# A state-space, pooling and expert backbone in fp32: the front of the kernel put in another order on all engines

## The chip, the cores and the metric

One core of one Trainium2 chip. The metric is the device time of one execution in microseconds, the median of three runs. The engines are TensorE (PE, with its weight loads as PEld), VectorE (DVE), ScalarE (ACT), GpSimd (POOL) and SyncE (SP), which only issues transfers. ACT and POOL issue transfers too.

## The reference

Two layers over 256 latent tokens and 256 context tokens of width 1024, batch 1, all in fp32. Cut to what matters here:

```python
m = silu(cond) @ ada_w[i] + ada_b[i]            # 1024 x 6144 per layer: shift, scale, gate, twice
u = rms_norm(h) * (1 + scale) + shift
# layer 0: 64 groups of 16 channels, 64 complex states, both directions, over context and latent
y = d * u + sum over directions of Re(h @ C),  h = scan of (B_bar u, lam_bar)
z = gelu(y);  out = z * sigmoid(z @ glu_w + glu_b)
h = h + gate * out
h = h + gate_f * (silu(a @ w_gate) * (a @ w_up)) @ w_down     # a = modulated norm of h, D_FF 2816
# layer 1: pooling mixer, then top-2 of 8 experts of width 3584, then the final norm
```

The modulation weights `ada_w` of both layers are 48 MB. The front of the kernel is the modulation, the state-space mixer and its gate; the dense channel mixer and the experts behind it stream the rest of the weights and are not touched.

## The kernel before, in words

Each engine runs one program written out by hand; semaphores order them. A *unit* is one 1 MB piece of `ada_w` (128 rows by 2048 columns) and four products with the two conditions as stationary operand; eight units fill one sum `n` of six, which ends with a bias product and `ada_sum`. ACT then copies the row (`mod_evac(n)`), and POOL loads the bias (`bias_in(n)`) and stores the row to memory (`mod_out(n)`). SP loads units in the order of `ADA_IN`, which names a place for each; a place is loaded again once the unit before it in that place was used (`ada_used`). `r0` and `r1` are the two slots of a ring, the other names are places whose tables live only for a time; `w0` to `w3` lie where weight pieces 2 to 5 of the dense mixer come later.

The mixer works on chunks of 8 positions. It goes so:

1. PE transposes x and context times the inverse norms (L877, `x_transpose`), ACT evicts them (`xn_evac`), and units 0 to 7 give shift and scale by channel (`mod_transpose`, `mod_channels`). ACT applies them (`modulate`, L551), and the tiles go to memory (`u_out`) and come back transposed (`U_in`).
2. VectorE makes table E in 8 blocks b of 5 passes (L1267 to L1277). PE transposes them (`E_transpose`, L897), ACT evicts them (`E_evac`). The blocks share one buffer, so VectorE waits for PE, and PE for ACT.
3. `e_matmul(b)` (L909) multiplies block b with the tokens; `e_evac(b)` evicts it. VectorE makes tables V and G (L1281 to L1316).
4. `kernels(b)` (L926) gives the in-chunk kernels T, which ACT evicts (`kernels_evac`), POOL sums and stores in two halves (`t_out`); `toeplitz_in(p)` (L586, ACT's queue, 8 transfers each) loads them as four tables into two buffers. VectorE scans the states over the chunks (L1323 to L1354), and `start_states` (L612) copies them.
5. `inside(b)` (L941) multiplies tokens with the tables, `from_states` (L952) adds the states. ACT applies gelu (L618, `y_gelu`), writes z to memory in rows (L623) and reads it back (L679) as `z_tok`; PE transposes it (L994), ACT evicts zT (L689), and PE makes the gate's four products (L1005), with three units behind each.
6. VectorE adds the bias to the gate, ACT takes the sigmoid (L694), VectorE multiplies and adds to the stream, ACT squares and takes the root, VectorE normalizes (L1391, L1392), PE transposes, and the dense mixer begins (L1024). Its operands are split in a high and a low part: ACT makes w_hi (L668), VectorE w_lo (L1401) and x_lo (L1411). Six rows for this (biases, gates, the norm's gain) are broadcast by ACT's queue (L510, semaphore `rows_a`), and VectorE's first operation on them is L1368.

Of the kernel before, what the change touches and what calls it, by code (L numbers as in the profile page):

```python
# [24 lines left out]
P = 128  # L25
# [25 lines left out]
def build(nc, x_in, ctx_in, cond_in, ada_w, ada_b, norm_mix, norm_ffn, norm_final,  # L51
# [14 lines left out]
    with ctx:  # L66
# [91 lines left out]
        def adab(n):  # L158

            return at((5760, k_off + 2048, k_off + 2048, 21056, 21056, 21056)[n], 512, of=s5_mem)  # L160
# [3 lines left out]
        ADA_IN = ("e0 e1 r0 r1 x0 x1 x2 x3  e0 e1 r0 r1  r0 r1 r0 r1 r0 r1 r0 r1 r0 r1  a0 a1 r0 r1 a0 a1 r0 r1"  # L164
                  "  w0 w3 w1 w2 a0 a1 r0 r1  w0 w3 w1 w2 w0 w3 w1 w2 w0 w3").split()
# [5 lines left out]
        def ada_loads(u):  # L171

            return ADA_IN[:u + 1].count(ADA_IN[u])

# [92 lines left out]
        def _(sp):  # L267
# [14 lines left out]
            def ada_load(first, last):  # L282

                for u in range(first, last):
                    l, r, k = u // (3 * KT), u // KT % 3, u % KT
                    slot = ADA_IN[u]
                    if ada_before(u):
                        sp.wait_ge(S("ada_used"), ada_before(u))
                    elif slot in ("a0", "a1"):
                        sp.wait_ge(S("tk_done"), 8)  # L290
                        sp.wait_ge(S("t_out"), 128)
                    elif slot in ("w0", "w3"):
                        sp.wait_ge(S("y_done"), 2)
                    elif slot in ("w1", "w2"):
                        sp.wait_ge(S("z_out"), 128)
                    sp.dma_start(ada_ring(u), ada_w[l, k * P:(k + 1) * P, r * 2048:(r + 1) * 2048]).then_inc(ada_full[slot], 16)
# [6 lines left out]
            for k in range(KT):  # L303
                sp.wait_ge(S("u_mod"), 2 * (k + 1))
                sp.dma_start(u_d[k * 8:(k + 1) * 8].rearrange("g h b a -> (g h) (b a)"), xnT[:, k]).then_inc(S(f"u_out{k // 4}"), 16)
# [5 lines left out]
            ada_load(KT + 4, 30)  # L311
# [58 lines left out]
        def _(pool):  # L370
            def bias_in(n):
# [3 lines left out]
                elif n == 3:  # L375
                    pool.wait_ge(S("y_done"), 2)
                else:
                    pool.wait_ge(S("ada_sum"), n)
                l, r = n // 3, n % 3
# [27 lines left out]
            bias_in(1)  # L407
            pool.wait_ge(S("d_in"), 16)
# [11 lines left out]
            bias_in(2)  # L420
            for b in range(4, 8):
                kernels_sum(b)
            kernels_to_dram(1)
            mod_out(2)
            for n in range(3, 6):
                bias_in(n)
                mod_out(n)
# [52 lines left out]
        def _(act):  # L480
# [42 lines left out]
            def xn_evac():  # L523

                for k in range(KT):
# [20 lines left out]
            def modulate(first, last):  # L546

                for k in range(first, last):
                    for s in range(2):
                        v = xnT[:, k].rearrange("p (b s a) -> p b s a", b=CH, s=2)[:, :, s]  # L550
                        nc.scalar.activation(v, v, ACT.Identity, bias=mod_shift[:, k, 1 - s:2 - s],  # L551
                                             scale=mod_scale[:, k, 1 - s:2 - s]).then_inc(S("u_mod"), 1)

# [59 lines left out]

            def y_gelu(h):
# [5 lines left out]
                act.wait_ge(S("z_ready"), 2 * (h + 1))  # L620
                for q in range(4):
                    c0 = (h * HG + q * BG) * GW
                    act.dma_start(z_d.rearrange("(b a) c -> a b c", b=CH)[:, :, c0:c0 + BG * GW],  # L623
                                  y_sb[32 * q:32 * q + 32, h]).then_inc(S("z_out"), 16)
# [35 lines left out]
            y_gelu(0)  # L660
            y_gelu(1)

# [15 lines left out]
            for t in range(TT):  # L678
                act.dma_start(z_tok[:, t], z_d[t * P:(t + 1) * P, :]).then_inc(S("z_in"), 16)  # L679
# [7 lines left out]
            for j in range(4):  # L687
                act.wait_ge(S("zt_done"), j + 1)
                nc.scalar.activation(zT[:, 2 * j:2 * j + 2], psum(2 + j % 2, 2, SEQ), ACT.Copy).then_inc(S("zt_out"), 1)  # L689
            mod_evac(4)  # L690
            for j in range(4):
                act.wait_ge(S("gate_in"), j + 1)
                v = u_tok.rearrange("p t (c n) -> p (t c) n", c=2)[:, j]
                nc.scalar.activation(v, v, ACT.Sigmoid).then_inc(S("sigm"), 1)  # L694
            act.wait_ge(S("glu_pe"), 4)
            squares(hlat, u_tok, small[:, 8:10], "sq1", "h1")
            act.wait_ge(S("ms1"), 1)
            nc.scalar.activation(small[:, 8:10], small[:, 8:10], ACT.Sqrt).then_inc(S("rt1"), 1)
            act.wait_ge(S("ada_used"), 38)
            ffn_high("gate", 0)  # L700
            ffn_high("up", 0)
            mod_evac(5)
# [136 lines left out]
        def _(pe):  # L839
# [121 lines left out]
            E_transpose(0)  # L961
            E_transpose(1)
            E_transpose(2)
            ada(8, 9)
            E_transpose(3)
            ada(9, 10)
            E_transpose(4)
            ada(10, 11)
            E_transpose(5)
            ada(11, 12)  # L970
            E_transpose(6)
            E_transpose(7)
            for b in range(8):
# [23 lines left out]
            pe.wait_ge(S("z_in"), 32)  # L997
            transpose_rows(z_tok, "zt_done", "zt_out", 0, 2)
            pe.wait_ge(S("zt_out"), 4)
            pe.wait_ge(S("glu_in"), 16)  # L1000
            pe.wait_ge(S("z_ready"), 4)
            for j in range(4):
                t, c = j // 2, j % 2
                for k in range(KT):
                    ins = mm(bank[4 + j][:, :], zT[:, k, t * P:(t + 1) * P], glu_sb[:, k, c * 512:(c + 1) * 512],  # L1005
                             start=k == 0, stop=k == KT - 1)
                ins.then_inc(S("glu_pe"), 1)
                ada(32 + 3 * j, 35 + 3 * j)
            ada(44, ADA_UNITS)
# [175 lines left out]
        def _(dve):  # L1185
# [78 lines left out]
            dve.wait_ge(S("b_dif"), 1)  # L1264
            dve.wait_ge(S("W_out"), 2)
            for b in range(8):
                tt(K1, over(B_dif, b), by(pwE, 0, b), MUL)  # L1267
                if b:
                    dve.wait_ge(S("et_done"), 4 * b - 2)
                else:  # L1270
                    dve.wait_ge(S("b_nim"), 1)
                link(tt(E_re, over(B_nim, b), by(pwE, 1, b), MUL))
# [355 lines left out]
```

## Time and profile before

| | |
|---|---|
| three runs | 1617.78 us median (1615.14 to 1620.29) |
| profiled execution | 1616.94 us, span 1615.3 us, granted clock 0.916 |
| busy in the span | PE 1409.3 (87%), PEld 1148.3 (71%), DVE 1149.5 (71%), ACT 909.6 (56%), POOL 59.1 (4%) |
| transfers | 493 MB, mean 305 GB/s |

The profile shows one execution. The page divides the span in 40 slices of 40 us; times in the views are microseconds from the span's start. A row of a timeline gives start, duration, engine, line of the kernel, operation, output and input, how many such instructions were merged, and in brackets the idle time before it with what ended it. SPq and ACTq are the transfers that SP and ACT issue. The granted clock of TensorE is a share of full speed: 1.00 is 2.4 GHz, 0.50 is 1.2 GHz.

### The profile page before, as it was taken

How to read it: one execution, taken by the hardware profiler on the slowest of the kernel's cores; microseconds unless marked ns; L12 is line 12 of the kernel's file. 1: busy time of each engine (PE TensorE's matmuls, PEld its weight loads, DVE VectorE, ACT ScalarE, POOL GpSimd, SP SyncE). 2: the span in 40 equal slices, each digit the busy share in tenths (PEclk: the TensorE clock that was granted, in tenths of full speed). 3: DMA queues.
4: the chain of work that ended last, by engine and by line, in shares of the span. 5: the costliest groups of instructions: out<-in, count | busy, mean ns of one | idle time of the engine just before them, and what ended most of it. 6: DMA issues, size and time to landing. Idle time of an engine off the chain costs nothing.

```text
span 1615.3 us, 19637 instructions
## 1 busy us (share of the span) xinstructions
PE 1409.3 (87%) x8150; PEld 1148.3 (71%) x8150; DVE 1149.5 (71%) x935; ACT 909.6 (56%) x770; POOL 59.1 (4%) x98
## 2 busy tenths in 40 slices
PE   4689555969999555999999999999999999999991
PEld 3378244349999444888888888888888888888881
DVE  7885920056454352889888888888888888889883
ACT  4555140144433132676777767767777678677761
POOL 0001401010000001000000000000000000000001
PEclk9755877979999776999999999999999999999996
DMA  8922988999555123999999999999999999999972
GB/s 343 178 57 90 231 227 312 398 368 412 185 190 199 51 97 130 388 366 374 405 365 371 405 367 373 397 377 374 388 387 371 392 377 380 385 372 384 378 271 93
DMA packets 96657, 493.13 MB, mean 305 GB/s; under 512 B 20096, under 2 KB 31616, under 8 KB 43056
## 3 DMA queue, kind: packets, MB, share of 16 engines
q1 hardware_dynamic: 75472, 453.44, 74.1%
q10 hardware_dynamic: 13904, 16.26, 3.8%
q0 software_dynamic: 7184, 22.08, 3.7%
q8 instruction: 67, 1.10, 0.3%
q14 instruction: 30, 0.25, 0.0%
HBM read 471.85 MB, written 19.90 MB: 304 GB/s over the span
## 4 chain that ended last, share of the span: by engine, by line
PE 82%; DVE 7%; DMA 5%; ACT 2%; issue 1%; ACTq 1%; POOL 0%; SPq 0%; DVEq 0%; POOLq 0%
PE bank L1116 13%; PE bank L1120 13%; PE bank L1117 13%; PE bank L1143 6%; PE bank L1144 6%; PE bank L1148 6%; PE bank L909 3%; PE bank L1024 3%; PE bank L1025 3%; PE bank L1029 3%; PE bank L855 2%; PE bank L1005 2%; DMA s_mem<-ada_w 2%; PE bank L1128 1%; PE bank L1051 1%
## 5 line engine op out<-in xcount | busy, mean ns | idle before, releaser
L1401 DVE TENSOR_TENSOR w_lo<-weight_ring,w_hi 128x2048 fp32r<-128x2048 f32 x369 | 824.2, 2286 | 76.8 <-ACT w_hi L668 76.1
L668 ACT ACTIVATE w_hi<-weight_ring 128x2048 fp32r<-128x2048 f32 x369 | 685.6, 1914 | 56.6 <-PE bank L1148 53.8
L1116 PE MATMUL bank<-w_hi,x_hi 128*128 128x512 f32 x896 | 355.4, 397 | 1.4 <-DVE x_lo L1521 1.4
L1117 PE MATMUL bank<-w_hi,x_lo 128*128 128x512 f32 x896 | 350.1, 391 | 0.0
L1120 PE MATMUL bank<-w_lo,x_hi 128*128 128x512 f32 x896 | 240.4, 390 | 1.2 <-DVE w_lo L1401 1.2
L1120 PEld LDWEIGHTS bank<-w_lo,x_hi 128*128 128x128 f32 x896 | 168.7, 188 | 37.0 <-DVE w_lo L1401 1.7
L1116 PEld LDWEIGHTS bank<-w_hi,x_hi 128*128 128x128 f32 x896 | 168.9, 188 | 35.8 <-DVE x_lo L1521 1.8
L1117 PEld LDWEIGHTS bank<-w_hi,x_lo 128*128 128x128 f32 x896 | 169.0, 189 | 33.6
L1143 PE MATMUL bank<-w_hi,h_hi 128*128 128x512 f32 x448 | 175.1, 391 | 1.4 <-DVE h_lo L1516 1.4
L1144 PE MATMUL bank<-w_hi,h_lo 128*128 128x512 f32 x448 | 174.4, 389 | 0.0
L482 ACT ACTIVATE s_mem<-bank 128x512 f32<-128x512 f32 (+5 forms) x119 | 65.4, 603 | 144.9 <-PE bank L865 56.6
L782 ACT ACTIVATE late_mem<-bank 128x512 f32<-128x512 f32 x56 | 33.5, 598 | 189.1 <-PE bank L1120 189.1
L1148 PE MATMUL bank<-w_lo,h_hi 128*128 128x512 f32 x448 | 119.8, 389 | 0.0
L1143 PEld LDWEIGHTS bank<-w_hi,h_hi 128*128 128x128 f32 x448 | 84.1, 188 | 18.9 <-DVE h_lo L1516 1.6
L1148 PEld LDWEIGHTS bank<-w_lo,h_hi 128*128 128x128 f32 x448 | 84.1, 188 | 17.6
L1144 PEld LDWEIGHTS bank<-w_hi,h_lo 128*128 128x128 f32 x448 | 84.1, 188 | 17.2
L1024 PE MATMUL bank<-x_hi,w_hi 128*128 128x256 f32 x352 | 87.0, 286 | 1.4 <-DVE x_lo L1411 1.4
L1025 PE MATMUL bank<-x_lo,w_hi 128*128 128x256 f32 x352 | 86.8, 286 | 0.0
L855 PE MATMUL bank<-s_mem,common_mem 128*2 128x512 f32 x384 | 60.1, 691 | 23.6 <-DMA s_mem<-ada_w 22.8
L1516 DVE TENSOR_TENSOR h_lo<-bank,h_hi 128x512 fp32r<-128x512 f32 x56 | 38.7, 692 | 55.8 <-ACT h_hi L790 55.8
L1024 PEld LDWEIGHTS bank<-x_hi,w_hi 128*128 128x128 f32 x352 | 68.7, 195 | 2.2 <-DVE x_lo L1411 1.8
L1025 PEld LDWEIGHTS bank<-x_lo,w_hi 128*128 128x128 f32 x352 | 68.7, 195 | 0.3
(241 smaller groups left out, 1223.5 us busy)
## 6 DMA issues: line engine op xcount, KB each, us to landing
weight_ring<-e_gate SPq DMA_DIRECT2D x112, 1024.0 KB, 7.2
weight_ring<-e_up SPq DMA_DIRECT2D x112, 1024.0 KB, 8.0
weight_ring<-e_down SPq DMA_DIRECT2D x112, 1024.0 KB, 7.1
s_mem<-ada_w SPq DMA_DIRECT2D x48, 1024.0 KB, 9.4
weight_ring<-w_gate SPq DMA_DIRECT2D x11, 1024.0 KB, 5.0
weight_ring<-w_up SPq DMA_DIRECT2D x11, 1024.0 KB, 6.7
weight_ring<-w_down SPq DMA_DIRECT2D x11, 1024.0 KB, 5.1
expert_rows<-late_mem POOLq DMA_DIRECT2D x1, 8192.0 KB, 56.3
```

What stands on the lines that cost most here:

```text
L482: nc.scalar.activation(dst, src, ACT.Copy).then_inc(S(name), n)
L668: nc.scalar.activation(w_hi[:, u % NPIECE], ring[:, u % NSLOT], ACT.Copy).then_inc(S("high"), 1)
L855: ins = mm(bank[n % 2][32 * q:32 * q + 2, :], cs[:, 1, k], ada_ring(u)[:, q * 512:(q + 1) * 512], start=k == 0, stop=False, tile_position= ...
L1024: mm(dst[f], wh[:, k, F[f]], x_hi[:, k], start=f == 0 and k == 0, stop=False)
L1025: mm(dst[f], wh[:, k, F[f]], x_lo[:, k], start=False, stop=False)
L1116: mm(dst, x_hi[:, 4 * half + k, 0:P], wh[:, k], start=half == 0 and k == 0, stop=False)
L1117: mm(dst, x_lo[:, 4 * half + k, 0:P], wh[:, k], start=False, stop=False)
L1120: ins = mm(dst, x_hi[:, 4 * half + k, 0:P], wl[:, k], start=False, stop=half == 1 and k == 3)
L1143: mm(bank[4 + h][:, :], h_hi[:, 2 * half + f], wh[:, f, cols], start=c == 0 and half == 0 and f == 0, stop=False)
L1144: mm(bank[4 + h][:, :], h_lo[:, 2 * half + f], wh[:, f, cols], start=False, stop=False)
L1148: ins = mm(bank[4 + h][:, :], h_hi[:, 2 * half + f], wl[:, f, h * 512:h * 512 + 512], start=False, stop=c == NF1 - 1 and half == 1 and f == 1)
L1401: tt(w_lo[:, u % NPIECE], ring[:, u % NSLOT], w_hi[:, u % NPIECE].bitcast(F32), SUB).then_inc(S("low"), 1)
```

## The change

In all five programs the front's work is put in another order; what is computed stays.

- PE: units 0 and 1 go ahead of the x transposes, `E_transpose(0)` stands between units 4 and 5, `e_matmul(0)` ahead of `E_transpose(7)`. One unit stands behind each of chunk products 1 to 7 (units 12 to 18), and one behind each `kernels(b)` (20 to 27). In `inside`, blocks 0 and 4 have none (28 to 33 behind the others).
- zT: PE transposes gelu's output `y_sb` directly, in two halves (`z_transpose(h)`), and ACT evicts it (`zT_evac(h)`). z still goes to memory and back, for the product with the gate. The gate's products are made by token halves t (`glu`), the first in two parts.
- VectorE: the small table work (L1281 to L1296) goes ahead of table E. Gate, sum and norm are done by token halves (`glu_half`), each with its own square and root on ACT. x_lo is made ahead of the first two w_lo.
- Transfers: the `u_out` stores go from SP to ACT's queue. Ring places, due loads and bias loads follow the new order; weight pieces 2 to 5 each wait for the last unit in their place and no longer for all units.

```diff
-        ADA_IN = ("e0 e1 r0 r1 x0 x1 x2 x3  e0 e1 r0 r1  r0 r1 r0 r1 r0 r1 r0 r1 r0 r1  a0 a1 r0 r1 a0 a1 r0 r1"
-                  "  w0 w3 w1 w2 a0 a1 r0 r1  w0 w3 w1 w2 w0 w3 w1 w2 w0 w3").split()
+        ADA_IN = ("e0 e1 r0 r1 x0 x1 x2 x3  e0 e1 r0 r1  r0 r1 r0 r1 r0 r1 r0 r1 r0 r1 r0 r1 r0 r1 r0 r1"
+                  "  r0 r1 a0 a1 r0 r1  a0 a1 r0 r1 w0 w3 w1 w2 r0 r1 w0 w3 w1 w2").split()
+        RING_SLOT = ("", "", "w0", "w1", "w2", "w3")
@@ SP
             ada_load(KT, KT + 4)
-            for k in range(KT):
-                sp.wait_ge(S("u_mod"), 2 * (k + 1))
-                sp.dma_start(u_d[k * 8:(k + 1) * 8]..., xnT[:, k])
...
-            ada_load(KT + 4, 30)
+            ada_load(KT + 4, 34)
-                elif u == 2:
-                    sp.wait_ge(S("ada_used"), ADA_UNITS)
+                elif RING_SLOT[u]:
+                    sp.wait_ge(S("ada_used"), ada_last(RING_SLOT[u]))
-            ada_load(30, 38)
+            ada_load(34, 40)
...
-            ada_load(38, ADA_UNITS)
-            sp.wait_ge(S("z_out"), 128)
-            sp.wait_ge(S("z_in"), 32)
+            ada_load(40, ADA_UNITS)
+            for t in range(TT):
+                sp.wait_ge(S(f"z_in{t}"), 16)
@@ ACT
+            def zT_evac(h):
+                for i in range(2):
+                    act.wait_ge(S("zt_done"), 2 * h + i + 1)
+                    nc.scalar.activation(zT[:, 4 * h:4 * h + 4]..., psum(2 + i, 4, 4, NCH)..., ACT.Copy).then_inc(S("zt_out"), 1)
+            xn_evac(0, 2)
             act.wait_ge(S("b_dif"), 1)
...
+            xn_evac(2, 4)
             act.wait_ge(S("pow_ready"), 1)
             powers_out(pwE, Npow[:, 1:CH + 1, 0], "W_out")
-            xn_evac()
+            xn_evac(4, KT)
+            E_evac(0)
             mod_evac(0)
             mod_channels()
-            modulate(0, 2)
-            E_evac(0)
-            modulate(2, 4)
             E_evac(1)
+            modulate(0, 4)
+            E_evac(2)
             modulate(4, KT)
-            for b in range(2, 8):
+            for b in range(3, 7):
                 E_evac(b)
+            e_evac(0)
+            E_evac(7)
+            e_evac(1)
+            e_evac(2)
...
             kernels_evac(7)
+            mod_evac(2)
             start_states(1, 0, 1)
             toeplitz_in(1)
-            mod_evac(2)
...
             y_gelu(0)
+            z_rows_out(0)
             y_gelu(1)
+            zT_evac(0)
+            z_rows_out(1)
+            zT_evac(1)
...
+            glu_half(0)
+            act.wait_ge(S("ada_used"), ada_last("a1"))
             ffn_high("gate", 0)
             ffn_high("up", 0)
+            mod_evac(4)
+            glu_half(1)
             mod_evac(5)
@@ PE
+            ada(0, 2)
             x_transpose()
-            ada(0, 8)
+            ada(2, 5)
+            E_transpose(0)
+            ada(5, 8)
             mod_transpose()
...
+            for b in range(3, 7):
+                E_transpose(b)
+                ada(5 + b, 6 + b)
+            e_matmul(0)
             E_transpose(7)
-            for b in range(8):
+            for b in range(1, 8):
                 e_matmul(b)
-                if b % 4 == 3:
-                    ada(12 + b // 4, 13 + b // 4)
+                ada(11 + b, 12 + b)
+            ada(19, 20)
             for b in range(8):
                 kernels(b)
-                ada(14 + b, 15 + b)
+                ada(20 + b, 21 + b)
+            u = 28
             for b in range(8):
                 inside(b)
-                ada(22 + b, 23 + b)
+                if b % 4:
+                    ada(u, u + 1)
+                    u += 1
             from_states(0)
             from_states(1)
-            ada(30, 32)
...
+            ada(34, 36)
+            z_transpose(0)
+            pe.wait_ge(S("zt_out"), 2)
+            pe.wait_ge(S("glu_in"), 16)
+            glu(0, 0, 4)
+            z_transpose(1)
+            ada(36, 38)
             pe.wait_ge(S("zt_out"), 4)
...
+            glu(0, 4, KT)
+            ada(38, 40)
+            glu(1, 0, KT)
+            ada(40, ADA_UNITS)
@@ DVE
+            def glu_half(t):
+                for j in (2 * t, 2 * t + 1):
+                    dve.wait_ge(S("glu_pe"), j + 1)
+                    link(tt(uq[:, j], bank[4 + j][:, :], half(bd[:, 0], j), ADD))
+                    dve.sem_inc(S("gate_in"), 1)
...
+                    link(tt(zq[:, j], zq[:, j], half(bd[:, 1], j), MUL))
+                    dve.wait_ge(S("sigm"), j + 1)
+                    link(tt(uq[:, j], uq[:, j], zq[:, j], MUL))
+                    link(tt(hq[:, j], hq[:, j], uq[:, j], ADD))
+                dve.sem_inc(S("h1"), 1)
+                col = small[:, 8 + t:9 + t]
+                dve.wait_ge(S("sq1"), t + 1)
+                ts(col, col, 1.0 / D, EPS, MUL, ADD).then_inc(S("ms1"), 1)
+                dve.wait_ge(S("rt1"), t + 1)
+                link(V.reciprocal(col, col))
+                link(stt(u_tok[:, t], hlat[:, t], col, bd[:, 2], MUL, MUL))
+                link(tt(u_tok[:, t], u_tok[:, t], bd[:, 4], ADD))
+                dve.sem_inc(S("u1_ready"), 1)
```

## Rows read from the trace of the kernel before

**Rows 1.** The chain of waits over the front: start us, us, what held it.

```profile
100.26 20.71 PE bank L909 x96
...
122.78 27.50 PE bank L909 x128
...
220.42 10.05 DMA common_mem<-kernel_scratch
...
241.87 7.08 PE bank L952 x246
...
261.74 1.09 ACT s_mem L618 x2
...
264.72 6.27 DMA z_scratch<-s_mem
...
281.76 3.73 PE bank L994 x16
...
286.17 7.13 PE bank L1005 x16
...
333.22 1.15 ACT late_mem L494 x2
...
349.92 0.58 PE bank L1024
```

**Rows 2.** Windows of 3 us: PE busy (instructions), granted clock, DMA share, GB/s.

```profile
87.00:90.00 3.00, 1.72 (x11) 0.55 0.64 265
...
150.00:153.00 3.00, 3.00 (x50) 0.50 0.02 5
...
156.00:159.00 3.00, 3.00 (x112) 1.00 0.68 191
```

**Rows 3.** Timeline of VectorE in the front.

```profile
43.64 1.22 DVE L1272 TENSOR_TENSOR s_mem<-s_mem 128x1024 f32<-128x1024 f32 x1 [8.99 <-PE bank L897]
...
87.49 1.23 DVE L1277 TENSOR_TENSOR s_mem<-s_mem 128x1024 f32<-128x1024 f32 x1
...
214.61 0.29 DVE L1354 TENSOR_TENSOR s_mem<-s_mem 128x128 f32<-128x128 f32 x1
303.01 1.23 DVE L1368 SCALAR_TENSOR_TENSOR late_mem<-late_mem 128x1024 f32<-128x1024 f32 x1 [88.11 <-DMA late_mem<-mod_scratch]
...
324.28 0.68 DVE L1378 TENSOR_TENSOR late_mem<-late_mem 128x512 f32<-128x512 f32 x1
...
336.12 1.28 DVE L1391 SCALAR_TENSOR_TENSOR late_mem<-common_mem,late_mem 128x1024 f32<-128x1024 f32 x1
...
341.39 4.49 DVE L1401 TENSOR_TENSOR w_lo<-weight_ring,w_hi 128x2048 fp32r<-128x2048 f32 x2
```

**Rows 4.** Timeline of PE: a unit, and the bias rows of a sum.

```profile
202.13 1.89 PE L855 MATMUL bank<-s_mem,common_mem 128*2 128x512 f32 x8 [10.93 <-DMA s_mem<-ada_w]
...
271.63 1.88 PE L865 MATMUL bank<-s_mem,common_mem 2*2 2x512 f32 x8
```

**Rows 5.** Timeline of ScalarE and of the transfers that it issues.

```profile
50.24 2.06 ACT L551 ACTIVATE s_mem<-s_mem 128x256 f32<-128x256 f32 x4
...
177.55 0.63 ACT L482 ACTIVATE s_mem<-bank 128x256 f32<-128x256 f32 x2 [10.39 <-DMA kernel_scratch<-s_mem]
...
178.73 5.75 ACTq L586 DMA_DIRECT2D common_mem<-kernel_scratch  x6
...
209.12 11.77 ACTq L586 DMA_DIRECT2D common_mem<-kernel_scratch  x8
...
229.43 8.83 ACT L612 ACTIVATE s_mem<-s_mem 64x768 f32<-64x768 f32 x8 [1.13 <-issue]
...
334.39 1.28 ACT L698 ACT_TABLE_LOAD   x1
...
335.79 3.69 ACT L668 ACTIVATE w_hi<-weight_ring 128x2048 fp32r<-128x2048 f32 x2
```

**Rows 6.** Timeline of the transfers that SP issues.

```profile
261.73 12.24 SPq L296 DMA_DIRECT2D s_mem<-ada_w  x8
```

More of the change, by code:

```diff
@@ L173, in ada_loads, with ada_last @@
             return ADA_IN[:u + 1].count(ADA_IN[u])
+        def ada_last(slot):
+            return max(u for u in range(len(ADA_IN)) if ADA_IN[u] == slot) + 1
         def ada_before(u):
@@ L374, in bias_in @@
                     pool.wait_ge(S("et_done"), 32)
-                elif n == 3:
-                    pool.wait_ge(S("y_done"), 2)
                 else:
                     pool.wait_ge(S("ada_sum"), n)
+                if n == 3:
+                    pool.wait_ge(S("T_ready"), 8)
+                if n == 4:
+                    pool.wait_ge(S("y_done"), 2)
                 l, r = n // 3, n % 3
@@ L407, in _ @@
             bias_in(1)
+            bias_in(2)
             pool.wait_ge(S("d_in"), 16)
@@ L419, in _ @@
             mod_out(1)
-            bias_in(2)
             for b in range(4, 8):
@@ L423, in _ @@
             kernels_to_dram(1)
+            bias_in(3)
             mod_out(2)
-            for n in range(3, 6):
-                bias_in(n)
-                mod_out(n)
+            bias_in(4)
+            mod_out(3)
+            bias_in(5)
+            mod_out(4)
+            mod_out(5)
             zeros = xT[:, 0:4].rearrange("p k n -> p (k n)")
@@ L521, in mod_evac, with xn_evac @@
                 copy(mod_sb(n), bank[n % 2][:, :], "mod_row")
-            def xn_evac():
-                for k in range(KT):
+            def xn_evac(first, last):
+                for k in range(first, last):
                     act.wait_ge(S("xn_pe"), k + 1)
@@ L552, in modulate @@
                                              scale=mod_scale[:, k, 1 - s:2 - s]).then_inc(S("u_mod"), 1)
+                for k in range(first, last):
+                    act.wait_ge(S("u_mod"), 2 * (k + 1))
+                    act.dma_start(u_d[k * 8:(k + 1) * 8].rearrange("g h b a -> (g h) (b a)"), xnT[:, k]).then_inc(S(f"u_out{k // 4}"), 16)
             def E_evac(b):
@@ L995, in transpose_rows, with z_transpose, glu @@
                     ins.then_inc(S(done), 1)
-            pe.wait_ge(S("z_in"), 32)
-            transpose_rows(z_tok, "zt_done", "zt_out", 0, 2)
-            pe.wait_ge(S("zt_out"), 4)
[L1000 to L1009, printed above, removed]
+            def z_transpose(h):
+                pe.wait_ge(S("z_ready"), 2 * (h + 1))
+                if h:
+                    pe.wait_ge(S("zt_out"), 2 * h)
+                for i in range(2):
+                    for b in range(4):
+                        ins = tr(psum(2 + i, 4, P)[:, b], y_sb[:, h, 4 * i + b], ident)
+                    ins.then_inc(S("zt_done"), 1)
+            def glu(t, first, last):
+                for c in range(2):
+                    for k in range(first, last):
+                        ins = mm(bank[4 + 2 * t + c][:, :], zT[:, k, t * P:(t + 1) * P], glu_sb[:, k, c * 512:(c + 1) * 512],
+                                 start=k == 0, stop=k == KT - 1)
+                    if last == KT:
+                        ins.then_inc(S("glu_pe"), 1)
+            ada(34, 36)
[5 more added lines that the diff above has]
+            ada(36, 38)
+            pe.wait_ge(S("zt_out"), 4)
+            glu(0, 4, KT)
+            ada(38, 40)
+            glu(1, 0, KT)
+            ada(40, ADA_UNITS)
             pe.wait_ge(S("u1_ready"), 2)
@@ L1262, in by @@
                 return table[:, j, b * BG:(b + 1) * BG].unsqueeze(3).to_broadcast([P, BG, CH, GW])
[L1264 to L1272, printed above, removed]
-                tt(E_re, E_re, K1, ADD).then_inc(S("E_re"), 1)
-                if b:
-                    dve.wait_ge(S("et_done"), 4 * b)
-                link(tt(E_im, over(B_re, b), by(pwE, 2, b), MUL))
-                tt(E_im, E_im, K1, SUB).then_inc(S("E_im"), 1)
-                dve.wait_ge(S("E_im"), b + 1)
             lr, li = tmp[:, 0], tmp[:, 1]
@@ L1296, in _ @@
             link(V.tensor_copy(tmp[:, 19], tmp[:, 10]))
+            dve.wait_ge(S("b_dif"), 1)
+            dve.wait_ge(S("W_out"), 2)
+            for b in range(8):
+                tt(K1, over(B_dif, b), by(pwE, 0, b), MUL)
+                if b:
+                    dve.wait_ge(S("et_done"), 4 * b - 2)
+                else:
+                    dve.wait_ge(S("b_nim"), 1)
+                link(tt(E_re, over(B_nim, b), by(pwE, 1, b), MUL))
+                tt(E_re, E_re, K1, ADD).then_inc(S("E_re"), 1)
+                if b:
+                    dve.wait_ge(S("et_done"), 4 * b)
+                link(tt(E_im, over(B_re, b), by(pwE, 2, b), MUL))
+                tt(E_im, E_im, K1, SUB).then_inc(S("E_im"), 1)
+                dve.wait_ge(S("E_im"), b + 1)
             shape = [P, CH, 2, GROUPS]
@@ L1393, in norm @@
                 dve.sem_inc(S(done), n)
-            norm(small[:, 8:10], 1, bd[:, 4], bd[:, 2], "u1_ready", 2)
             def low(u, n, loads=None):
@@ L1411, in _ @@
                 tt(x_lo[:, 2 * j:2 * j + 2], psum(j % 2, 2, SEQ), x_hi[:, 2 * j:2 * j + 2].bitcast(F32), SUB).then_inc(S("x_lo"), 1)
+            ffn_low("gate", 0)
+            ffn_low("up", 0)
             def ffn_h(c):
```

73 lines of the change are left out of this document (26 added, 47 removed).

## The prediction

> **What bounds the kernel now.** I read the page first: PE is busy 87% of the span, but in its 40 slices the first nine, up to about 360 us, are ragged for every engine, and behind them PE is full. All that the diff touches lies in that front, before the first dense product (L1024). So the time moves by what that start moves, 349.92 us in the chain of waits [rows 1], and everything behind it keeps its length. The kernel is as long as the front plus a tail that I leave alone.
>
> Then I read the chain of waits over the front in order of time. The reader is to see five stretches: VectorE making the chunk tables one after another up to 88.7 [rows 3]; PE multiplying chunks (L909) from 100.26 to 150.28, with unit 12 between 120.97 and 122.78 [rows 1]; the kernels and the two `inside` halves, where loads decide (a unit waited 10.93 us for its weights [rows 4], the kernel tables 10.05 us [rows 1]); from 241.87 the product with the states, the round trip of z through memory and the gate's products [rows 1]; and then VectorE and ScalarE in turn up to 349.92. I looked at the clock by windows because the chunk products take 6.9 us each (7 in 48.2): it is granted 0.50 there, the 1.2 GHz level, in all windows from 90 to 153, with PE busy without a gap from 102 on. It fell at about 87 while PE waited between transposes, and stood at 1.00 once kernels and units ran back to back at 156 [rows 2].
>
> **The change, part by part.** The sum is made against the profiled execution, 1616.94 us (span 1615.3, 1.64 around it), which lies 0.84 below the median of the three runs.
>
> *Tables first.* VectorE waited 8.99 us for PE in chunk 0 [rows 3], since its transposes stood behind units 0 to 7 and the channel rows. Now they stand behind unit 4. One chunk is five passes of 1.22 us, 6.05 a chunk. The small table work (L1281 to L1296, 3.3 us) goes ahead, where nothing waits for it, and so also leaves the stretch behind chunk 7. Starting near 31, eight chunks would end at 79.4. ScalarE stops them twice: E_evac(2) and E_evac(3) now stand behind four tiles of modulate each (twice the 2.06 of [rows 5], 4.1) and behind the `u_out` issues that leave SP. Stepping chunks 3 and 4 through, I get 2.4 us of stall each, end 84 instead of 88.7. PE's chunk product 0 fits in before chunk 7's transposes, but E_evac(7) stands behind e_evac(0). So chunk product 1 starts at about 88, not 100.26: 12 earlier. If the moved issues cost ScalarE nothing it is 14, and if they cost 0.5 us each on the path it is 10.
>
> *A unit behind each chunk product.* Between product 1 and product 7 stood one unit; now six (12 to 17), and the bias rows of unit 15. At the half level a unit is 1.89 and a bias 1.88 [rows 4]: 5 x 1.8 + 1.9 = 11 us more. Product 7 ends at 88 + 50 + 11 = 149 against 150.28. The 12 us are nearly spent, 1.3 remain; what they buy is five units less later. Units 18 and 19 then start the kernels at 152.6, half a microsecond late; GpSimd covers that, since the next gate is the first half of T reaching memory (177.55, a 10.39 us wait [rows 5]).
>
> *Kernels and inside.* No unit stands now between inside(0) and inside(1), so the 10.93 us wait is off the path. inside(0) and inside(1) end at 194 instead of 207. The third table load waits then for T's second half in memory, 197, and goes out at 197.6 in place of 209.12. Its issue took 11.8 and the load landed at 230.5 [rows 5, 1]. With the same durations it lands at 219, and with an issue as short as the first load's (six of its eight parts 5.75, so 7 [rows 5]) at 214; I take 217. The fourth load is next to be late: issued to about 218, with the eight state copies (8.83 [rows 5]) behind it on ScalarE, 227. VectorE's scan, done at 214.9 [rows 3], becomes 213.6 and is covered by that. So the product with the states starts at 228 (call it F), 14 earlier than 241.87. Bounds: 20 earlier with short issues all through, 3 earlier if loads and issue both stretch and only the unit's wait is partly won.
>
> *zT straight from gelu.* The product still ends at F + 19.9, where gelu starts [rows 1]. Units 34 and 35 (0.94 each at the full level, half of 1.89), eight transposes (half of 3.73) and two evictions bring the first gate product to F + 25; before, the transposes alone began at F + 39.9. Four half-products of 7.1, the other transposes, four units and a bias (1.0 full) end both gate halves at F + 59.6 instead of 81.8.
>
> *The rows become the bound.* VectorE's first operation there (L1368) needs six broadcast rows, which ScalarE asks for behind the readback of z. It ran at 303.01, 32.0 after z was in memory (264.72 + 6.27) [rows 1, 3]. z now goes out later: its second half stands behind zT_evac(0), 4.2 us, so it is in memory at F + 33.3. SP had put 8 units and two weight pieces in front of those rows from 261.73 [rows 6]; now the like is mostly out of the way and six units compete. So I take 27 instead of 32: rows at F + 60. Bounds: the 32 as measured, or rows that hide wholly behind the gate products.
>
> *Gate and norm by halves.* From the rows on: 1.2 for L1368; per quarter four passes of 0.72 [rows 3], 5.8 a half; square, root and reciprocal 2.9 (333.22 to 336.12 [rows 1, 3]); two norm passes 2.6 (half of 336.12 to 341.39 [rows 3]). A half is 11.4. Half 1 finds ScalarE in two weight copies (3.69), a row copy and a table load (1.28) [rows 5], 1.6 more. So both are done at F + 60 + 1.2 + 11.4 + 13.0 = F + 85.6. The step to the first dense product took 8.6 from 341.39, with two w_lo passes (4.49 [rows 3]) ahead of x_lo; they are now behind it, 5.9. Start at F + 91.5 against F + 108.05: 16.5 earlier.
>
> The table loads are the place where a rule speaks against this: sigmoid, root, sigmoid, root are two loads more. The row has the load at 334.39, 1.28 us long, and the root ran directly behind it [rows 5]. The Trainium skill (ScalarE: Activation LUTs, "Table sets: the hidden batching unit") tells one to group calls by set, and under "What ACT_TABLE_LOAD costs" gives about 2.66 us a switch, load and drain; by it the sum would be at most 2.8 us more. I stay with the row.
>
> **Sum.** 14 + 16.5 = 30.5 off 1616.94: 1586.4. I predict 1586. The tail costs nothing: weight pieces 2 to 5 can load once units 44 to 47 are used, and the large clearing write still starts a few microseconds before the dense products.
>
> **Rivals.**
> 1. The clock rises in the chunk stage. At 1.00 a chunk product would be 3.5 and a unit 0.9. From product 5 on (unit 15 and its bias are 3.7 us of long streams together) that is 3 x 3.4 + 2 x 0.9, 12 us: 1574. From product 1 on it is 7 x 3.4 + 6 x 0.9 + 1, 30, less what ScalarE's evictions and VectorE's G tables then hold, about 25: 1561. Against it: unit 12 in the same company, and unit 13 behind product 7, changed nothing [rows 2]. The Trainium skill (TensorE: Matmul & The Clock Gate, "Why this matters for your kernels") says that work without a pause brings the full clock; the trace disagrees for these products, 50 us at 0.50.
> 2. The rows hide. Then half 1 waits for the last gate product only: F + 59.6 + 2.9 + 2.9 + 2.6 + 5.9 = F + 74, 17.5 less: 1569.
> 3. The kernel tables stay late (F only 3 earlier): 1597. For it: each load's issue blocked ScalarE up to 11.8 us [rows 5].
> 4. Slower: units sit in the product chain in order, and 20 of them pass through two ring slots, each load asked only when the slot's last unit is used. One such wait cost 10.93 [rows 4]. If the 14 units 20 to 33 wait 2.2 us each on the path, the 30 are gone; beyond that it is slower, 1622 at 2.6. Against: the kernels stage has slack up to 177, and in `inside` loads of two more slots serve.
>
> **Chances.** Forecast 0.46 (its own range 1577 to 1595: half the bounds of F and of the rows), rival 1 0.21, rival 2 0.12, rival 3 0.14, rival 4 0.05, and 0.02 for several small losses that leave no change. A measurement tells 0.3% from no change, 5 us. Faster 0.93, same 0.02, slower 0.05. The range reaches to rival 3's end, with a little for its bounds, and down to the deeper half of rival 1: 1557 to 1602.
>
> **What would show it.** Right: chunk products from about 88 at 0.50; the third kernel-table load issued near 197; the first gate product 25 us behind the states' product; L1368 still waiting for a DMA, near F + 60; four table loads of 1.28 in the gate. Wrong: windows at 1.00 between 95 and 150 (rival 1), L1368 waiting for nothing, or PE waiting for `ada_w` between products. My weakest number is F: if the table loads' landing is set by other traffic, it moves by up to 11 us.

## The result and the profile after

The change took 1610.74 us (median of 20 runs, 1594.17 to 1616.66), the kernel before 1618.07 beside it (20 runs, 1611.77 to 1622.02): ratio 0.995, 95% interval 0.9929 to 0.997. It is faster by 0.5%, where 2% were forecast, and lies outside the range. The profiled execution took 1608.14 (span 1606.6). Its dense products start at 341.05 in place of 349.92 [rows 1], and what lies behind them keeps its length: 1606.6 - 341.05 is 1265.6, before it was 1265.4. So the question is where in the front 21.5 of the forecast 30.4 stayed.

The chain of waits of the changed kernel (start us, us, what held it), with the lines that answer to [rows 1]:

```profile
88.07 6.72 PE bank L942 x32
...
149.60 1.86 PE bank L888 x8
...
172.46 8.60 DMA kernel_scratch<-s_mem
...
194.82 7.24 DMA kernel_scratch<-s_mem
...
212.12 11.30 DMA common_mem<-kernel_scratch
...
235.85 5.88 PE bank L985 x205
241.74 2.12 issue
243.86 3.70 PE bank L985 x128
247.56 2.22 issue
249.78 3.70 PE bank L985 x128
253.48 2.77 issue
256.25 2.93 PE bank L985 x49
...
263.53 12.63 DMA z_scratch<-s_mem
...
279.81 28.66 DMA late_mem<-mod_scratch
...
308.49 1.24 DVE late_mem L1420
...
341.05 0.58 PE bank L1075
```

The chunk products go as forecast: product 1 at 88.07, product 7 ends at 149.60. From there the chain runs over transfers. With F the start of the product with the states (235.85, forecast 228), the product ends at F + 23.3 (forecast 19.9), z is in memory at F + 40.3 (33.3), the first operation that needs the broadcast rows runs at F + 72.6 (60). The gate's four products were done at 296.4, 12 earlier. The last row load alone holds the chain for 28.66. From the rows to the dense products it takes 32.6 (forecast 31.5).

While those six row loads were under way, 279.3 to 308.4, the queues of the changed kernel show this (packets, MB, share of the DMA engines; q1 holds SyncE's transfers, q10 ScalarE's):

```profile
q1 hardware_dynamic: 1205, 7.98, 65.7%
q10 hardware_dynamic: 1129, 4.10, 35.0%
```

The engines are full (101% between the two), but two thirds of the bytes are modulation weights and later pieces; q10 also carries the readback of z. SyncE's timeline in the same kernel shows what:

```profile
276.18 22.49 SPq L302 DMA_DIRECT2D s_mem<-ada_w  x8
298.76 0.39 SPq L340 DMA_DIRECT2D late_mem<-pool_w  x1
```

Units 40 to 47 were asked from 276.18, the rows from 277.10 (behind the readback of z): the arrival of z in memory (276.16) releases both. Most of what follows tests whether transfers took the gain.

### The profile page after: what moved, and what is told of

Same layout as the page of the kernel before. It is cut to its first block, busy times and chain, and to the rows that moved or that the text cites. A ratio compares the mean times of both kernels' runs of the same rounds, so it can differ in the third digit from the quotient of the medians.

```text
span 1606.6 us, 19653 instructions
## 1 busy us (share of the span) xinstructions
PE 1404.9 (87%) x8150; PEld 1140.4 (71%) x8150; DVE 1149.9 (72%) x937; ACT 912.0 (57%) x773; POOL 59.0 (4%) x98
## 4 chain that ended last, share of the span: by engine, by line
PE 80%; DVE 7%; DMA 6%; ACT 3%; issue 2%; ACTq 1%; POOL 1%; SPq 0%; DVEq 0%; POOLq 0%
PE bank L1167 13%; PE bank L1171 13%; PE bank L1168 13%; PE bank L1194 6%; PE bank L1195 6%; PE bank L1199 6%; PE bank L942 3%; PE bank L1075 3%; PE bank L1076 3%; PE bank L1080 3%; DMA late_mem<-mod_scratch 2%; PE bank L888 2%; PE bank L1179 1%; PE bank L1102 1%; PE bank L1103 1%
## 5 line engine op out<-in xcount | busy, mean ns | idle before, releaser
L489 ACT ACTIVATE s_mem<-bank 128x512 f32<-128x512 f32 (+5 forms) x119 | 65.1, 605 | 105.2 <-PE bank L942 33.4
```

Of the source, the lines that this page charges most:

```text
L489: nc.scalar.activation(dst, src, ACT.Copy).then_inc(S(name), n)
```

## The experiments

The kernel before ran beside each, at 1617.5 to 1619.9 (medians; experiment 9 has one execution of each kernel, 1623.35 before). Ratios are to it. Executions of one kernel differ in the clock granted over the chunk products (experiment 4), and most medians are of four; so the readings go by the traces, and by times from F where F moved.

**1. Later loads held back.** SyncE waits for the six rows before it asks for units 40 to 47.

```
+            sp.wait_ge(S("rows_a"), 96)
             ada_load(40, ADA_UNITS)
```

> The changed kernel, but SP holds units 40 to 47 (and the two small loads behind them) until the six rows have arrived. Theory traffic (the rows come late because SP's 1 MB pieces share the transfer engines with them): the rows arrive 12 to 15 us behind z instead of 32, VectorE's first operation on them moves from 308 to about 290, units 40 to 47 run behind it and end by about 315, the first dense product comes at about 323 instead of 341; 1590 to 1594. Theory order (the rows come late because ACT asks for them late, whatever else moves): the rows still need about 30 us, and the units behind them cost some us on top; 1610 to 1620.

Measured 1593.87, ratio 0.9848 (0.982 to 0.9876). The chain of this kernel:

```profile
241.06 5.88 PE bank L986 x205
...
283.89 11.55 DMA late_mem<-mod_scratch
...
304.69 13.89 DMA s_mem<-ada_w
318.63 1.89 PE bank L889 x8
...
329.01 0.58 PE bank L1076
```

The last row load holds the chain for 11.55 instead of 28.66, with nothing but its company removed. F is 5 later than the change's here (product 1 of the chunks began at 92.81, 4.7 later), and the dense products still start 12 earlier. The held units, last to arrive now, are the new bound (318.63).

**2. Rows asked early.** Four of the six rows stand behind the first z stores, two behind the second, the loads of SyncE as in the change. (The six old row loads further down go.)

```
             z_rows_out(0)
+            act.wait_ge(S("mod_out"), 128)
+            rows(bd[:, 0], glu_b, "rows_a")
...
             y_gelu(1)
             zT_evac(0)
             z_rows_out(1)
+            rows(bd[:, 4], mod_d[0:1, 3 * D:4 * D], "rows_a")
+            rows(bd[:, 5], mod_d[0:1, 5 * D:6 * D], "rows_a")
```

> The changed kernel, but four of the six rows are asked for when the first half of the product with the states is done (about 249) and the other two right behind the stores of z (about 265), not behind z's readback (277). Theory order: all six are there by about 285, the first dense product at about 320; 1587 to 1592. Theory traffic: the same bytes pass the same queue at the same third of the rate, so z's readback is now what comes last, at about 295 to 300; a gain of 5 to 10 us; 1600 to 1605.

Measured 1591.46, ratio 0.9843 (0.9811 to 0.9876). VectorE starts on the rows at 285.14, and TensorE's timeline shows who is last now:

```profile
314.31 1.04 PE L889 MATMUL bank<-s_mem,common_mem 128*2 128x512 f32 x8 [1.55 <-DMA s_mem<-ada_w]
...
322.54 0.58 PE L1076 MATMUL bank<-x_hi,w_hi 128*128 128x256 f32 x1 [1.41 <-DVE x_lo L1469]
```

Either way of freeing the rows is worth 17 to 19 against the change, and in both the last two modulation units become the bound.

**3. Units out of the kernels stage.** Units 20 to 23 all behind `kernels(3)`, to bring T's first half out earlier.

```
                 kernels(b)
-                ada(20 + b, 21 + b)
+                if b >= 3:
+                    ada(20 if b == 3 else 20 + b, 21 + b)
```

> The changed kernel, but units 20 to 23 stand behind kernels(3) instead of one behind each of kernels(0) to kernels(3). Theory ring (the product with the states starts 8 us later than I forecast because the units' loads, 1.4 to 1.8 us of wait each, hold the first half of T): T's first half reaches memory 3 to 4 us earlier, the product with the states starts 3 to 5 us earlier, and the time falls by the same; 1604 to 1608. Rival (T's way through GpSimd and memory is set by other transfers): no change in the start of the product with the states; 1609 to 1612.

Measured 1617.33, ratio 0.9998 (0.9982 to 1.0013): 6.6 slower than the change. Neither of its theories held. Its chain:

```profile
167.43 5.07 DMA s_mem<-ada_w
172.54 1.93 PE bank L888 x8
174.49 8.50 DMA s_mem<-ada_w
...
192.38 13.81 DMA common_mem<-kernel_scratch
...
246.83 5.88 PE bank L985 x205
```

The four units, each waiting for its own load in two slots, now stand one after another in front of kernels 4 to 7, and F is 11 later. One unit behind each kernel was the better order.

**4. Gate and norm whole.** No halves; zT and the rest as in the change, except that ScalarE's two weight copies then stand behind the whole gate and a row copy (`mod_evac(4)`) ahead of it.

> The changed kernel, but gate, sum and norm are done as before over both token halves with one square pair, one root and one norm, x_lo still ahead of w_lo. Theory late rows (the rows come after all four gate products, so halves overlap nothing and only pay the second root, its table loads and ACT's weight copies between): from the rows to the first dense product 27 us instead of 32.6; 1604 to 1606. Rival (the halves still save, since the two engines overlap): 3 to 6 us more; 1613 to 1617.

Measured 1603.48 (1590.76 to 1613.11), ratio 0.993 (0.9905 to 0.9955), an interval that overlaps the change's. What tells is the trace: rows (297.30) to dense start (323.94) is 26.6, against 32.6 by halves. When the rows come last, halves have nothing to lie beside, and in the order of the change they cost 6: ScalarE's weight copies, a row copy and a table load (318.9 to 324.3 in the change) stand between the two. Halves with the weight copies moved behind them were not tried beside late rows, so the 6 is not the price of halving alone. But the profiled execution also held a surprise, in its windows (PE busy and instructions, ..., granted clock, DMA share, GB/s):

```profile
90.00:100.00 10.00, 10.00 (x88) 8.14 (x87) 2.04 (x2) 9.43 (x14) 0.00 (x0) 1.00 0.55 179
100.00:110.00 10.00, 8.38 (x55) 5.01 (x57) 9.54 (x9) 8.89 (x13) 0.00 (x0) 0.78 0.39 138
```

The same stretch of the change, which has the same instructions there:

```profile
90.00:100.00 10.00, 10.00 (x48) 8.17 (x47) 1.94 (x2) 4.14 (x6) 0.63 (x2) 0.50 0.25 75
```

The clock stayed at the 2.4 GHz level through the first chunk products (3.7 each), F was 225.31, and this execution took 1590.76.

**5. Rows early and gate whole.** The edits of experiments 2 and 4 together.

> Rows asked early as in the second experiment and the gate, sum and norm whole as in the fourth. Theory A, halves cost only because the rows arrive after the gate products have ended: with the rows early there is a second pair of products (about 292 to 306) for the first half's gate and norm to lie beside, so taking the halves away leaves a whole chain of about 17.7 behind the last product (323.56 to 341.25 in the trace before), dense start about 10 later than with early rows alone, total 1598 to 1603. Theory B, halves cost some 7 whatever the rows do (more table loads and small instructions): total 1583 to 1587.

Measured 1596.98, ratio 0.9878 (0.9834 to 0.9922), 5.5 over experiment 2, with overlapping intervals. In the trace the last gate product ends at 300.2 and the dense products start 23.6 behind it (323.79); by halves it was 16.9 (305.7 to 322.54). So the direction of theory A is right: halves pay once the rows are early. The size of 10 was not reached. In absolute time the dense products start only 1.3 later, since this execution had part of the high clock (0.60 from 110 to 150) and F at 232.37 against 238.00. From the last gate product it is 6.7, since in experiment 2 the last units and not the halves came last: its second norm ended at 314.30, and with the 6.0 from there to the dense products of this run (317.79 to 323.79) halves alone would start them at 320.3, which is 9 less than whole (an estimate).

**6. The kernel before with early rows.** The same move of the six row loads, nothing else.

> The kernel before with only this: four of the six row loads asked between its two gelus, the last two behind the second. Theory A: before the change the gate products (ending at 323.6) set the dense stage's start and the rows (there by 303) did not, so nothing is to be had, 1614 to 1620; the slack that the early rows use was made by the change. Theory B: the early rows are worth their 20 to 25 by themselves, in any order of the front: 1593 to 1600.

Measured 1622.57, ratio 1.0026 (1.0009 to 1.0043): nothing gained, 4 lost. Its last gate product ends at 328.7; in the kernel before it was 323.65:

```profile
316.57 7.08 PE bank L1005 x16
```

There the rows were in use from 303.01 [rows 3], 20.6 earlier. The wait for the rows that cost the change its gain was no cost before.

**7. Less traffic behind kernels and inside.** Ten of the units 22 to 33 load 128 of 2048 columns.

> The change, with the loads of units 22 to 29, 32 and 33 cut to a sixteenth (128 of 2048 columns), which leaves out that part of the weights: same instructions, 9.4 MB less traffic between about 160 and 236. Theory A, the kernel tables' way through memory and TensorE's gaps there are slowed by these loads: the states' product starts 6 to 9 earlier (227 to 230 in place of 235.9), the second table store and the third table load come down from 7.2 and 11.3 towards 5 and 7, total about 1602 to 1604, since rows and z stores behind it stay as they are. Theory B, that way is paced by its own packets of a few hundred bytes and by what is ahead of it on ScalarE: the start moves by less than 2, total 1608 to 1612.

Measured 1596.32, ratio 0.985 (0.9814 to 0.9887), lower than either theory's total. The profiled execution took 1598.57, with the clock at 0.50 in the chunk stage as in the change's 1608.14. Its chain:

```profile
173.34 4.75 DMA kernel_scratch<-s_mem
...
191.79 6.15 DMA kernel_scratch<-s_mem
...
204.00 10.70 DMA common_mem<-kernel_scratch
...
227.09 5.89 PE bank L986 x205
...
253.37 12.98 DMA z_scratch<-s_mem
...
269.96 29.22 DMA late_mem<-mod_scratch
```

F is 227.09, 8.8 earlier, and about where the prediction had it. The stores of T fall from 8.60 and 7.24 to 4.75 and 6.15, and the third table load's issue from 10.0 (202.08 to 212.12) to 6.0; only its landing hardly moves. Behind F all stays: the dense products start at F + 104.7, in the change at F + 105.2.

**8. First gate and up weights last.** Experiment 2, with the second copy of zT ahead of the second z store, the first dense weights behind units 40 to 47, and ScalarE's copies of them behind the second gate half. SyncE's part:

```
-            sp.dma_start(at(P, 3, P), consts[:, 1:4]).then_inc(S("consts_in"), 16)
-            ffn_load("gate", 0)
-            ffn_load("up", 0)
             ada_load(40, ADA_UNITS)
+            sp.dma_start(at(P, 3, P), consts[:, 1:4]).then_inc(S("consts_in"), 16)
+            ffn_load("gate", 0)
+            ffn_load("up", 0)
```

> Rows early as in the second experiment, the second copy of z's transposes out of PSUM moved ahead of the second z store, the constants and first gate and up weights (2.2 MB) asked behind units 40 to 47, and their copies on ScalarE behind the second gate half. Theory A, what is left with early rows is the arrival of the last two units (314 in that trace) and behind them the modulation row: 2.2 MB at some 420 GB/s is 5.2, the gate products end some 8 earlier, dense start 317 to 319 in place of 322.5, total 1586 to 1588. Theory B, the first gate weights then arrive last and are the new bound: 1590 to 1595.

Measured 1587.09 (1584.01 to 1588.96), ratio 0.9802 (0.9776 to 0.9828), the fastest of all. With the clock at 0.50 and F at 236.22, 0.4 behind the change's, the dense products start at 316.87, 24.2 earlier. Which of the three moves is worth how much over experiment 2 was not separated; the last wait is still a load:

```profile
236.22 5.88 PE bank L986 x205
...
297.67 6.56 DMA s_mem<-ada_w
...
316.87 0.58 PE bank L1076
```

**9. The states' product without traffic.** SyncE asks for the gate weights, x and units 34 to 39 only when that product has ended.

```
+            sp.wait_ge(S("y_done"), 2)
             sp.dma_start(glu_sb[:, :], glu_v).then_inc(S("glu_in"), 16)
```

> The change, with SyncE holding the loads of the gate weights, x and units 34 to 39 until the product from the states has ended, so that the stretch of that product is free of traffic; everything behind it comes later, so the total is not what is looked at. Theory A, the three idle stretches of TensorE inside that product (2.1, 2.2 and 2.8 in the change's trace, 7.1 together) are its instructions arriving late through the DMA engines that the loads keep busy: they come down to 3 or less together, and the product ends some 18 to 20 behind its start in place of 23.3. Theory B, they belong to the instruction stream at these points whatever the traffic: 6 to 8 together, the product ends 22 to 24 behind its start.

One execution, 1618.58 beside 1623.35. Its chain has the product in one piece, 510 instructions with no idle time:

```profile
236.56 14.30 PE bank L986 x510
```

The product ends 14.3 behind its start, not 23.3, which is theory A and more than its 18 to 20. In the change three gaps of 2.12, 2.22 and 2.77 and a slower last piece (2.93 for 49 instructions, the clock at 0.61 from 255 to 259.2) came with the loads beside it. The last two gaps follow 128 instructions each, and queues named "instruction" move three packets from 236 to 251; this fits instructions arriving through the same DMA engines, which was not tried by itself.

**10. and 11. Smaller packets.** Each load of units 40 to 47 in four pieces of 512 columns: first as one transfer with a finer shape, then as four transfers (shown).

```
+                    for c in range(pieces):
+                        sp.dma_start(ada_ring(u)[:, c * n:(c + 1) * n],
+                                     ada_w[l, k * P:(k + 1) * P, r * 2048 + c * n:r * 2048 + (c + 1) * n]).then_inc(ada_full[slot], 16)
```

> The change, with each load of units 40 to 47 written as four pieces of 512 columns a partition (2 KB in place of 8 KB); bytes, order and waits stay. In the change's trace, while the six row loads were under way (279.3 to 308.4), the two queues sent nearly as many packets (1129 of rows, 1205 of SyncE), and the bytes went 4.1 MB to 8.0 MB because SyncE's packets are the larger ones. Theory A, the queues take turns by the packet: SyncE's packets then hold 2 KB, rows get some two thirds of the bytes, the six rows land in 14 to 18 in place of 28.7, and the total is 1598 to 1603. Theory B, the share goes by bytes or by transfers outstanding: rows 27 to 30 as before, total 1608 to 1614. Theory C, the pieces are joined again on the way to the queue and the packets stay as they were: nothing moves, and the run tells nothing.

> The change, with each of the loads of units 40 to 47 made as four transfers of 512 columns, so that the pieces cannot be joined again; bytes and order stay, SyncE issues 24 transfers more. Theory A, turns go by the packet: the packets of these loads fall to about 2 KB, the rows get half to two thirds of the bytes while they are under way, and the six land in 14 to 20 in place of 28.7; in an execution with the clock at 0.50 in the chunk stage the dense products start 8 to 13 earlier than in the change (328 to 333). Theory B, the share goes by the bytes that are outstanding: the rows take 27 to 30, the dense products start at 339 to 343 with that clock.

The finer shape measured 1603.49 (1593.97 to 1616.33), ratio 0.9919 (0.9873 to 0.9964), overlapping the change. In its queues SyncE's packets stayed large (1447 for 8.12 MB) and the rows took 29.41: theory C, it tells nothing of the share. Its profiled execution, 1593.97, again had the clock at 1.00 from 90 to 100. The four transfers measured 1595.80, ratio 0.9865 (0.9833 to 0.9898). While the rows load (285 to 303.2), the queues of this kernel show:

```profile
q10 hardware_dynamic: 1152, 4.19, 57.5%
q1 hardware_dynamic: 1473, 2.69, 41.8%
```

SyncE's packets are now 1.8 KB (2.69 MB over 1473) in place of 6.6, the rows have the larger part of the bytes, and the chain has the last row load at 15.62:

```profile
287.56 15.62 DMA late_mem<-mod_scratch
...
335.75 0.58 PE bank L1079
```

Same order, same bytes, same waits: the share went by the packet. The window above also holds stretches in which one queue had little to send; from 288 to 300, where both have work throughout, the packets are equal in number, so SyncE's queue was not short of work because of its more numerous issues:

```profile
q10 hardware_dynamic: 852, 3.12, 64.9%
q1 hardware_dynamic: 853, 1.55, 36.2%
```

F was 244.15 in this execution, 8 later than in the change, so the dense products start only 5 earlier in absolute time, but at F + 91.6 against F + 105.2. The Trainium skill (DMA: Bandwidth & Descriptors, "Queues, rings and completion order") says that a DMA engine takes turns between the queues that have work, a packet at a time; the trace agrees where both queues are full, 1129 packets beside 1205 in the change and 852 beside 853 here.

**12. All of it.** Experiment 8 with units 20 to 47 in four transfers each.

> The eighth experiment's order (rows early, first gate and up weights behind units 40 to 47), and the loads of units 20 to 47 each made as four transfers of 512 columns. Theory A, turns by the packet also decide the kernel tables' way through memory, whose packets are about 0.5 KB against some 7 KB of a unit's: with 2 KB ones it is less held up, the states' product starts 4 to 8 earlier than in the eighth (228 to 232 in place of 236.2), total 1579 to 1584. Theory B, that way shares the rate otherwise, and the units, which TensorE waits for in order, come later behind it: the start moves by less than 2 or later, total 1586 to 1592.

Measured 1595.66, ratio 0.9861 (0.9827 to 0.9896), 8.6 over experiment 8 and above both theories' totals; in kind it is theory B, with F at 238.0. Its chain:

```profile
211.72 13.56 DMA common_mem<-kernel_scratch
...
249.18 13.95 DMA s_mem<-ada_w
263.17 1.04 PE bank L893 x8
```

The kernel tables' load gained nothing (13.56, in experiment 8 12.43), and SyncE's issues came on the path (seven of 1.1 to 3.2 in the chain), so that unit 35 held TensorE until 263.17. Small pieces helped where the rows waited behind large ones, and did not help here.

## Why the prediction was wrong, step by step

*Tables first* and *a unit behind each chunk product* held: 88.07 and 149.60 against 88 and 149, the clock at 0.50 in that execution.

*Kernels and inside* lost 7.9 of the 21.5: F came at 235.85 (forecast 228). T's halves were in memory at 181.1 and 202.1, where the prediction had them no later than before (177 and 197). GpSimd covered the late start of the kernels only for the first three, and waited 2.98 for the fourth: TensorE had waited for units 20, 21 and 22,

```profile
156.45 1.04 PE L888 MATMUL bank<-s_mem,common_mem 128*2 128x512 f32 x8 [1.57 <-DMA s_mem<-ada_w]
...
160.44 1.04 PE L888 MATMUL bank<-s_mem,common_mem 128*2 128x512 f32 x8 [1.42 <-DMA s_mem<-ada_w]
...
164.80 1.04 PE L888 MATMUL bank<-s_mem,common_mem 128*2 128x512 f32 x8 [1.80 <-DMA s_mem<-ada_w]
```

the first stores of T were asked at 170.78 (168.99 before), and the last of them took 8.60 (6.8 before). The third table load took 21.3 from issue to landing (202.08 to 223.42), as long as before, where 19.4 had been taken. The last step went by another path than forecast: not ScalarE's state copies (done at 231.4) but TensorE's products behind that load, 12.4 to F. Experiment 7 shows that the loads of units 22 to 33 lengthen this stretch: without most of their bytes F is 8.8 earlier. How much of that the new order added, and how much such loads cost before, it does not separate. Rival 3 (F only 3 earlier) was half true, F is 6 earlier.

*zT straight* held in what it saved: both gate halves were done at F + 60.5 (59.6). That is partly luck: the product with the states ended 3.4 late, and the rest took 37.2 in place of 39.7. I had carried the 19.9 over from the kernel before, where the traffic ended before the product did (DMA share 0.06 from 258.00 to 261.70, in the change 1.03 from 252.00 to its end). Experiment 9 shows what these loads can do to the product, 14.3 without and 23.3 with them.

*The rows become the bound* failed most. I named the bound and mis-sized two terms: z was in memory at F + 40.3 instead of F + 33.3 (3.4 from the product's end, 6.4 from its last store, which took 12.63 instead of 6.27 [rows 1], less 2.8, since `zT_evac(0)` delayed that store by 1.4 and not by 4.2), and the rows came 32.3 behind z instead of 27. With 0.3 that the prediction rounded away (33.3 + 27 taken as 60) this makes 12.6. Why the last store took twice as long was not tried by itself; it took 12.4 to 13.0 in experiments 1, 7 and 9 too. I had expected six units to compete less than eight; what counted is that 1 MB pieces were asked just ahead of the rows and did not stop coming. Experiments 1, 2 and 11 show it from three sides: alone, earlier, or beside smaller packets the rows are in use at F + 54.4, F + 47.1 and F + 59.1 in place of F + 72.6. That the step from F to the dense products is 91.6 with smaller packets, where 91.5 had been forecast, is luck: z was late there too (F + 39.2), and the rows came 19.9 behind it.

*Gate and norm by halves*: 32.6 against 31.5. The sum was right, but behind late rows the halves as ordered here are a loss of 6 against the whole (experiment 4), which the prediction didn't compare. Four table loads of 1.28 stand in the trace, and the root starts 0.02 behind its own (317.43 + 1.28, then 318.73), so the row was the price. The Trainium skill (ScalarE: Activation LUTs, "What ACT_TABLE_LOAD costs") has about 2.66 us a switch with the drain; the trace shows the 1.28 and no drain behind it.

7.9 + 12.6 + 1.1 is 21.6, the whole of the error.

*Rivals.* Rival 1 did happen, in some executions: the profiled ones of experiments 4 and 10 had the high clock over the first products. In experiment 10 F is 16.0 earlier than in the change, and from F to the dense products it takes as long (104.9 against 105.2):

```profile
219.85 5.88 PE bank L988 x205
```

In experiments 5, 9 and 12 the clock was high for a part of that stage (0.89 from 140 to 150, 0.67 from 120 to 130 in the other two). Two of the change's 20 executions, 1594.17 and 1595.02, lie where the high clock would put them; their granted clock over the whole span was 0.930, as in the profiled one of experiment 4, and 0.915 to 0.922 in the other 18. So the forecast's clock was the common case but not a certain one. Why it stays up in one execution and not in another is open: the traces of the change and of experiment 10 are alike up to 84, and in both TensorE then waits 2.55 for ScalarE ahead of the last table transposes; from 84 to 87 the clock is 0.72 in the one and 1.00 in the other. Rival 2 became true only with the rows moved. Rival 4's waits were there (4.93 and 7.21 on the chain between 151 and 165); a part of them is in T's late first half.

## What to carry to other kernels

When work on the compute engines is pulled forward, the transfers behind it don't come forward with it: price each transfer on the new path by the bytes that share its stretch, not by its duration in the old trace. Small, urgent loads must be asked ahead of large ones, or the large ones held or cut into smaller transfers while they are under way; here that was worth 15 to 24 us against the change (medians of experiments 1, 2, 8 and 11), two to three times the 7 that the reordering alone gave. Splitting a chain into halves paid here only while one half had something to lie beside (experiments 4 and 5).

## What the runs showed of the hardware

Two queues that both had work shared the DMA engines nearly packet for packet (1129 and 1205), so their bytes went as their packet sizes, 3.6 and 6.6 KB; cutting one side to 1.8 KB nearly halved the time of the last load on the other, 28.7 to 15.6. One stream of 510 small matmuls took 14.3 us with the DMA engines quiet for its first two thirds and half busy behind, and 23.3 with them full. The granted clock from 90 to 100, in the same work of the changed order, was 0.50 in most profiled executions and 1.00 in two.
